# Weighing the rows of x in four column quarters of TensorE in place of two halves

## The diff under test

The stationary operand of each matmul of the `px` units is 32 channels wide in place of 64, and its output goes to one of four quarters of the PSUM rows in place of one of two halves. Per tile of channels there are four matmuls of 32 x 64 outputs in place of two of 64 x 64. The operands, the bank, the order of units and all waits and signals stay.

```diff
             for k in range(KT):
-                for hh in range(2):
-                    c = k * P + HD * hh
-                    mm = T.matmul(ps[HD * hh:HD * hh + HD, u % NBANK, 64 * k:64 * k + 64], raw[chunks[0] % NRAW][:, c:c + HD], pt2[:, i, :],
+                for q in range(4):
+                    c = k * P + 32 * q
+                    mm = T.matmul(ps[32 * q:32 * q + 32, u % NBANK, 64 * k:64 * k + 64], raw[chunks[0] % NRAW][:, c:c + 32], pt2[:, i, :],
                                   start=True, stop=True, skip_group_check=True)
             mm.then_inc(s_unit, 1)
```

## What the kernel has to compute

```python
xn = rms_norm(x, norm_w)
z = xn @ w_in                       # q, k, v, ...
v = z[...]                          # values, 64 per head
...
s = jnp.einsum('brnqhd,brnkhd->brnhqk', qb, kk) * ATT_SCALE
s = jnp.where(valid[None, None, :, None], s, NEG_INF)
lse = jax.nn.logsumexp(s, axis=-1)
p = jnp.exp(s - lse[..., None])
o = jnp.einsum('brnhqk,brnkhd->brnqhd', p, vv)
```

## Baseline

| | |
|---|---|
| time, median of 3 runs | 359.18 us (359.17 to 359.42) |
| profiled execution, its own time | 361.7 us |
| its span, slowest core (core 4) | 359.9 us |
| spans of cores 0 to 7 | 357.1, 354.8, 355.6, 355.1, 359.9, 354.7, 354.2, 358.2 us |
| TensorE busy: matmuls, weight loads | 349.2 us (97%), 337.1 us (94%) |
| VectorE, ScalarE, GpSimd busy | 191.7, 115.5, 7.5 us |
| line 574, matmul records | 256, first at 175.1 us, last at 191.8 us (core 4) |
| DMA | 90.38 MB, mean 251 GB/s |

### Its profile

How to read it: one execution, slowest core, us unless ns; L and a number is a source line. 1 busy time by engine, 2 the same in 40 slices (tenths; PEclk the granted TensorE clock), 3 DMA queues, 4 the chain that set the end, 5 groups by cost and what they waited for, 6 DMA issues and landing times.

```text
span 359.9 us, 7749 instructions; the slowest of 8 cores (354.2 to 359.9 us)
## 1 busy us (share of the span) xinstructions
PE 349.2 (97%) x3132; PEld 337.1 (94%) x3132; DVE 191.7 (53%) x555; ACT 115.5 (32%) x236; POOL 7.5 (2%) x13
## 2 busy tenths in 40 slices
PE   8999999999999999999959999999999999999997
PEld 8899999999999999977849899999999999999997
DVE  1337789998999999989682215432222222210000
ACT  2424477544644323537743730130000000000000
POOL 0000020000000000000210000000000000000000
PEclk9999999999999999999998999999999999999999
DMA  7999999589979593299987178888888988889940
GB/s 191 308 334 342 344 335 321 177 270 322 320 156 222 136 240 125 79 310 316 249 254 216 66 245 292 249 288 280 308 295 287 300 290 301 256 258 308 296 143 15
DMA packets 24603, 90.38 MB, mean 251 GB/s; under 512 B 2852, under 2 KB 4388, under 8 KB 24168
## 3 DMA queue, kind: packets, MB, share of 16 engines
q1 hardware_dynamic: 24424, 89.41, 79.8%
q10 hardware_dynamic: 144, 0.48, 0.6%
HBM read 88.27 MB, written 7.08 MB: 265 GB/s over the span
## 4 chain that ended last, share of the span: by engine, by line
PE 67%; DVE 20%; DVEq 6%; issue 3%; DMA 2%; ACT 1%; ACTq 0%; SPq 0%
PE ps L561 58%; DVE conv L1043 11%; DVEq L1038 4%; DMA xg<-xg 2%; DVE wlo L975 2%; DVE xs L995 2%; PE ps L574 2%; PE ps L620 1%; DVE xsq L981 1%; DVE xlo L1005 1%; DVE kT L1033 1%; PE ps L585 1%; ACT xhi L788 1%; PE ps L656 1%; PE ps L668 1%
## 5 line engine op out<-in xcount | busy, mean ns | idle before, releaser
L561 PE MATMUL ps<-nx,raw 128*128 128x132 f32 x704 | 79.5, 276 | 0.0
L561 PEld LDWEIGHTS ps<-nx,raw 128*128 128x128 f32 x704 | 79.4, 190 | 0.0
L1043 DVE SCALAR_TENSOR_TENSOR conv<-ubuf,vx,conv 128x128 f32<-128x128 f32 x240 | 71.8, 347 | 4.7
L561 PEld LDWEIGHTS ps<-xn,raw 128*128 128x128 f32 x384 | 45.5, 193 | 2.2 <-issue 1.7
L561 PE MATMUL ps<-xn,raw 128*128 128x132 f32 x384 | 46.5, 280 | 0.0
L561 PE MATMUL ps<-ax,raw 128*128 128x132 f32 x352 | 39.8, 276 | 0.0
L561 PEld LDWEIGHTS ps<-ax,raw 128*128 128x128 f32 x352 | 39.7, 190 | 0.0
L561 PE MATMUL ps<-xw,raw 128*128 128x162 f32 x256 | 36.5, 302 | 0.4 <-DVE xw L1165 0.3
L561 PEld LDWEIGHTS ps<-xw,raw 128*128 128x128 f32 x256 | 35.6, 189 | 1.1 <-issue 0.5
L533 PE MATMUL ps<-xhi,whi 128*128 128x344 f32 (+3 forms) x96 | 32.0, 333 | 0.0
L535 PE MATMUL ps<-xhi,wlo 128*128 128x344 f32 (+3 forms) x96 | 30.3, 316 | 0.0
(11 more groups left out here) (183 smaller groups left out, 454.1 us busy)
## 6 DMA issues: line engine op xcount, KB each, us to landing
raw<-weights SPq DMA_DIRECT2D x128, 512.0 KB, 5.8
raw<-xp SPq DMA_DIRECT2D x8, 512.0 KB, 8.5
kvs<-cache SPq DMA_DIRECT2D x7, 584.0 KB, 17.9
xs<-x SPq DMA_DIRECT2D x4, 896.0 KB, 13.1
raw<-weights SPq DMA_DIRECT2D x8, 384.0 KB, 4.8
kcT<-kcT SPq DMA_DIRECT2D x1, 1152.0 KB, 8.6
vc<-vc SPq DMA_DIRECT2D x1, 1152.0 KB, 12.0
kvs<-cache SPq DMA_DIRECT2D x1, 1016.0 KB, 18.9
```

Of the source, the lines that this page charges most:

```text
L561: mm = T.matmul(bank(u), raw[n % NRAW][:, o:o + P], x[:, k, :], start=k == 0, stop=k == nk - 1)
L1043: V.scalar_tensor_tensor(dst, src, w, dst, ALU.mult, ALU.add)
```

## Expected

The prediction took TensorE's instruction order, busy 97% of the span, as the bound. To 359.2 us it added 0 for arithmetic and 3.8 for packet stalls left after hiding: 363.0 us, range 358.8 to 368.0.

## On the chip

New time over old: 1.020, so slower.

With quarters the kernel took 366.24 and 366.61 us against 359.2 us before, a ratio of 1.020 (95% interval 1.0176 to 1.0225): 7.2 us slower.

The account below looks back on a forecast made before the run.

Parts of the forecast that it names:

- the arithmetic stays level: In the px units (line 574), quarter records were to cost half as much, about 0.94 us a unit again: 0 us.
- the loss comes from the supply of instructions: In the px units, TensorE was to wait for instruction packets, each lasting 1.8 us with twice the instructions: +3.8 us.
- The interval between packets: Instruction packets for TensorE in the px units were to come every 3.5 us, estimated between 1.8 and 8.1.
- The sum of the stops: Px stalls: 2.5 us per three-unit run, the first leaving 0.6 after hiding, single units about 0.7; in all +3.8 us.
- the hidden part: A 1.86 us TensorE wait for VectorE on core 1 was to absorb that much of a longer units 1 to 3.
- The forecast's way to the other side: Packets fetched far enough ahead, core 4's 3.30 us stall falls elsewhere, slowest core nears the others: about 357.5 us; faster 0.10.

## Afterwards

### Why the prediction was right, and where it was short

The main cause: TensorE ran out of instructions. With quarters the 512 matmul records of the eight px units (line 574, where the change acts) last 14 ns each, so that the 254 instructions that TensorE gets in one packet are used up in 1.8 us, while the packets let it go on only every 3.4 to 6.0 us (4.6 on average, from one resumption to the next). TensorE stood still for 4.7 to 7.4 us per core, in two to four stops exactly 127 records apart, each ending some 1.3 to 1.6 us after a packet had landed. That it is the number of instructions in a short time, and not the form, is shown by three things. Between the stops quarters kept the pace of halves, 0.90 us a unit against 0.94. With three full-width matmuls more ahead of each tile, in both kernels, quarters took 417.5 and 418.0 us and halves 418.8 us, with no stop in either. And 704 instructions more in the last units of the kernel, where a packet lasts 7 us, left the time at 0.998 (0.992 to 1.004) of before.

- That the arithmetic stays level was right. Read from a line of 32-wide matmuls of the kernel before (13 ns a record), it came out at 14.1 ns, 0.90 us a unit against 0.94. The reason given with it, that the change moves the same columns, was wrong: each of the narrow matmuls moves the 64 columns again, so that their number doubles, and the line that the price was read from moves 4 columns. That the price held was not shown by it.
- That the loss comes from the supply of instructions was right: two packets more were fetched (27 for 25), and the stops are where a packet ends. The Trainium skill, "Runtime: NRT & Kernel Launch", section "Instruction fetch mechanics", says that instructions come in blocks of 16 KiB, 256 instructions, the next one being fetched while the current one runs; packets of 16,384 bytes and stops 254 instructions apart agree with the size; what the other two are is not shown. That the fetch goes on beside the work agrees in part: the next packet started 1.2 to 3.7 us after TensorE had gone on, and a block lasts 1.8 us, so that some fetches began when it was already used up. The same section calls the crossing mostly hidden: that holds for the last units here (packets 7 to 8 us apart, no stop) and not for these, where a crossing cost 0.6 to 3.9 us.
- The interval between packets was put too low: 3.5 us, taken as an estimate between 1.8 and 8.1; it was 4.6. The sum of the stops still came out near, 5.7 us before the hidden part against 6.0 measured, and that is luck: two errors cancelled. The forecast charged 1.7 us for each of some 3.4 packets; there were 22 stops on eight cores, 2.75 a core, of 2.2 us each. The hidden part was right: the wait for VectorE (1.7 to 2.0 us on seven cores, 0.7 on core 4) disappeared.
- The term that was missing is what follows a stop. After its stops core 0 had a granted clock of 0.50 from 190 to 195 us, 1.2 of 2.4 GHz, and the matmuls up to 202 us took 3.5 us more than at full clock. On core 6 the 32 records after the px units took 5.43 us in place of 3.76, and every core had one such fall of the clock or more. In the two executions that were compared no core kept a mean clock of 1.000 (0.981 to 0.995); in the profile before five of eight did.
- And the metric is the slowest of eight cores. Core 6, with stops of 5.9, less a hidden wait of 1.7, plus 1.7 for the clock, was due 5.9 us later and was 5.6 (354.2 to 359.8 us). Core 0, which ended last, paid 3.5 us for the clock in place of 1.7: 364.8 us of span. Hence 366.4 us where 363.0 was foretold; +7.2 against +3.8 us. Part of that gap lies in the 359.2 us that both are counted from: the average core lost 5.1 us, and 23 further executions of the kernel before took 359.3 to 364.1 us (median 361.7).
- The forecast's way to the other side, that packets are fetched far enough ahead and the lone stop of 3.3 us on core 4 falls elsewhere, did not come about: on core 6 the next packet started 1.2 and 2.3 us after TensorE had gone on with the last one, and no next packet was in hand when it was needed.

### What to carry to other kernels

Count instructions per microsecond, not matmuls alone: a float32 matmul of this kernel is four instructions, and a stretch in which 254 of them last under about 4 us is fed at the limit. At 3.7 us (halves) one of the eight cores of the kernel before stopped, at 1.8 us (quarters) all of them, at 7 us and more none; between 3.7 and 7 us nothing was run. In a trace, stops with no shown cause in the middle of a unit, 127 matmul records apart, are the sign; compare them with the times of the instruction queue's packets. Splitting matmuls into narrow column tiles was free where each record lasts long (132 columns in halves, 56.5 ns), and a stop costs more than itself if the clock falls behind it. Before a difference of some us is believed on one set of executions, look at the average core and at repeats: this kernel's own time spreads over 5 us.

### What the runs showed of the hardware

- A full-width float32 record (128 stationary channels) with 64 moving columns costs 112 ns, a half 29.5 and a quarter 14.1 ns. A unit of eight tiles is 16, 32 or 64 records, 1.8, 0.94 and 0.90 us, and loads the same stationary columns each time. At full width the moving columns do not set the price: 132 of them cost 113 ns. In halves they do: 132 of them cost 56.5 ns, 64 cost 29.5. The Trainium skill, "TensorE: Matmul & The Clock Gate", section "LDWEIGHTS (loading the stationary operand)", gives the load as the columns divided by 1.2, in ns. The 107 ns that this makes for 128 columns is near the 112 measured; the 53 and 27 ns for 64 and 32 columns are nearly twice the 29.5 and 14.1 measured, so that for records in column tiles the rule does not hold here. That the load is what sets the full-width record is argued, not shown: no run separates it from the rest.
- A wait on a semaphore that is already reached costs TensorE time: with 1,024 of them among short matmuls, some 512 instructions by the packets, the kernel took 50 us longer, 0.1 us an instruction, for the most part at half the clock.
- Dropping 5.5 MB of copies hardly shortened the stops between packets (mean 5.6 against 6.0 us per core); the DMA engines stayed busy 0.64 to 0.80 of the time there.
- While TensorE stood still between packets, 3.4 us was the shortest time from one resumption to the next: 1.2 us to the start of the packet, 0.9 for the packet and 1.3 until TensorE went on, each at its least.
